# A decoder layer with three token mixers: where the substitution starts, which banks the state updates use, and how the dense pieces are dealt

## The chip, the cores and the metric

The kernel runs on the 8 cores of one Trainium2 chip. Each core computes 64 of the 512 tokens of the output (for that it needs all tokens up to its own), and no core waits for another. The time is the device time of the slowest core in microseconds. One program of five instruction streams runs on each core: TensorE (PE, and PEld for its weight loads), VectorE (DVE), ScalarE (ACT), GpSimd (idle here) and SyncE (SP), which issues every DMA.

## The reference

```python
h = rms_norm(x, norm1_g)
gdn_qkv, gdn_z, gdn_a, gdn_b, sb_qkv, mem_q, gate_logits = split(h @ w_in)
# A: gated DeltaNet, chunks of 64, per head; lower = strict(kb @ k.T) * decay
t_inv = triangular_solve(eye + lower, eye, unit_diagonal=True)
u, w = t_inv @ vb, t_inv @ (kb * exp(gc))
for chunk in chunks:                       # the state is carried on
    v_new = u_i - w_i @ state
    o_i   = q_dec_i @ state + a_qk_i @ v_new
    state = state * g_last_i + k_dec_i.T @ v_new
# B: stick-breaking attention; C: softmax attention into mem
mix = sum(sigmoid(gate_i) * (branch_i @ W_br_i) for i in (gdn, sb, mem))
x = x + mix @ w_o
x = x + square(relu(rms_norm(x, norm2_g) @ w_up)) @ w_down
```

d_model is 1024, 4 heads of 128, 256 memory tokens, a feed-forward width of 4096, all in float32.

## The kernel before

**Weights.** They stream through SBUF in 77 units of 1 MB, in order, each into one of 16 slots (4 of ring, 7 of late_ring, 5 in mixers; the last 12 open when early data is done with). A planner gives each unit the slot that is free at the lowest count of finished pieces, and SyncE waits for that count (piece_done) or for a named signal (spread, mem_oT, o_sb, q_summed) before it issues the load (`load`, L588 to L594). The queue is in order, so a load that waits holds up all behind it. The last 45 units or so are: gate_gdn, the three branch projections br_sb, br_mem, br_gdn (2 units each), wo (4), then up0, up1, down0, up2, down1, up3, down2, down3 (4 each, units 45 to 76).

**Pieces.** A dense piece is the work on a unit or part of one. The gates, z and br_sb are cut into two pieces a unit, br_mem and the rest from br_gdn on into one. A gate or br_sb piece is two matmuls (the profile shows four records), about 1 us.

**Order.** `make_timeline` writes out one order that all engines follow, each with its own part of every step. The mixer part is a list `steps` of named steps, a list `FILLER` of dense pieces and attention steps, and a list `FILLED` that says how many fillers go ahead of each step. The steps: four gdn_gram (decay factors and key products of a pair of chunks, ending in the blocks to be inverted), spread, solve_rows (TensorE broadcasts the rows of the 16x16 diagonal blocks by matmuls into four banks in turn; ScalarE copies the even pairs of rows, VectorE the odd ones, L1274 and L1679), solve (15 steps of two operations on VectorE, L1688 and L1689, begun when all rows are there), then for each of four chunk pairs t: inv_T, inv_X, inv_P (block products that join the inverses from 16 to 64), gdn_kT and gdn_vT (transposes of keys and values), gdn_uw, gdn_read and gdn_update for two chunks each. Work for pair t+1 lies between the chunks of pair t: after gdn_update(t,0) come inv_P(t+1,0), gdn_kT(t+1), gdn_read(t,1), inv_X(t+1,1). inv_X and the transposes share bank pa[3]; inv_P's transposed product is in pac[2], which is in bank pa[2].

**The state.** gdn_update writes to `added`: one half to bank pa[2], the other to att[1], a bank that the two attentions have used. VectorE adds both to the state (L1730). Since pa[2] also holds inv_P's product, inv_P waits for g_state, and gdn_update waits until g_T's use of that bank is over (inv_T_ready).

**Masks.** In gdn_gram VectorE multiplies the decays by key norm and by a triangular mask, one operation a head on 64 columns (L1652). own_gram uses the last pair's masked decays for the core's own query chunk.

**After the mixers.** gdn_out normalises the DeltaNet output on VectorE, gdn_oT transposes it, and br_gdn, wo and the feed-forward part follow. br_gdn shares bank 0 with br_sb, wo shares bank 1 with br_mem.

Lines in the rows: L761 dense matmuls of the core's own tokens, L722 ysb, L735 osb, L919 mem_T, L928 mem_out, L784 inv_T, L778 inv_X and inv_P, L790 key and value transposes, L974 spread, L1024 and L1029 gdn_uw, L1042 gdn_read, L1063 and L1070 gdn_update, L1076 gdn_oT, L1693 and L1694 key products, L1715 and L1717 inv_P's subtractions, L1703 and L1709 the operands of the block products.

Of the kernel before, what the change touches and what calls it, by code (L numbers as in the profile page):

```python
# [10 lines left out]
P = 128  # L11
# [15 lines left out]
class Plan:  # L27


    def __init__(self, d_model, seq, n_mem, d_ff):  # L30
# [23 lines left out]
        self.own_stage("br_sb", 2, H, 0, parts=2)  # L54
        self.own_stage("br_mem", 2, H, 1)
        self.own_stage("br_gdn", 2, H, 0)
# [90 lines left out]
    def pieces_of(self, name):  # L147
# [10 lines left out]
          "ysb", "mem_scores", "ysb", "ysb", "ysb", "mem_norm", "ysb", "ysb", "mem_T", "ysb", "ysb", "mem_out", "osb", "osb",  # L158
          "z", "z", "z", "z", "sb_out", "own_gram", "gate_sb", "gate_sb", "q_sums", "gate_sb", "q_norms"] + \
    ["gate_sb"] * 5 + ["gate_gdn"] * 8 + ["br_sb"] * 4  # L160

FILLED = [
# [6 lines left out]
]  # L169


def make_timeline(plan):
# [12 lines left out]
    def dense_to(name, part=None):  # L185

        ends = plan.pieces_of(name)
        dense((ends[-1] if part is None else ends[4 * part + 3]) + 1 - placed[0])
# [82 lines left out]
    for t in range(TT):  # L271
        steps.append(("gdn_uw", t))
        ahead = [[("inv_T", t + 1)], [("inv_X", t + 1, 0)], [("inv_P", t + 1, 0), ("gdn_kT", t + 1)],
                 [("inv_X", t + 1, 1)], [("gdn_vT", t + 1), ("inv_P", t + 1, 1)]] if t + 1 < TT else [[]] * 5
        steps += ahead[0]
        for c in range(2):
            steps += [("gdn_read", t, c), *ahead[1 + 2 * c], ("gdn_update", t, c), *ahead[2 + 2 * c]]
# [9 lines left out]
    placed[0] = max(st[1] for st in timeline if st[0] == "dense") + 1  # L287
    dense_to("br_mem")
    step("gdn_oT")
# [15 lines left out]
def hybrid_layer_core(nc, plan, x, x_T, mem, mem_T, params, consts, stream, out):  # L305
# [10 lines left out]
    with ctx:  # L316
# [147 lines left out]
        def unit_ap(u, kts):  # L464
# [8 lines left out]
            factors_ready rk_ready q_scaled q_T_done q_T_ready sb_scored sb_scaled sb_abs sb_exp sb_ln sb_sp  # L473
            sb_after sb_summed sb_arg sb_weights sb_att y_ready o_sb_copied sb_oT o_sb spread_made row_bank_0 row_bank_1 blocks_ready
            mem_scored mem_max mem_exp mem_prob mem_T_done mem_probs_T mem_oT o_mem z_tanh g_bcast g_grams
# [35 lines left out]
        g_vnew = slab_G[:, 2, 0:2 * DH].rearrange("p (b d) -> p b d", b=2)  # L511
        added = [pa[2][:, 0:2 * DH].rearrange("p (b d) -> p b d", b=2), att[1][:, 0:2 * DH].rearrange("p (b d) -> p b d", b=2)]
        g_T, g_X = chunks_of(3, 0), chunks_of(3, 1)
# [128 lines left out]
        def _(pe):  # L642
# [157 lines left out]
            for what, *i in TIMELINE:  # L800
# [164 lines left out]
                elif what == "solve_rows":  # L965
# [3 lines left out]
                    for n in range(BLOCK // 2):  # L969
                        if n >= 4:  # L970
                            pe.wait_ge(S[f"row_bank_{n % 2}"], n // 2 - 1)
                        for r in range(2):
                            row = 2 * n + r
                            ins = pe.matmul(pa[n % 4][:, r * 256:(r + 1) * 256], spread[row // 4][:, row % 4, :], blocks,  # L974
                                            start=True, stop=True)
                        ins.then_inc(S["spread"], 1)
# [18 lines left out]
                elif what == "inv_P":  # L995
# [3 lines left out]
                    if n == 0:  # L999
                        if t:  # L1000
                            pe.wait_ge(S["g_state"], 2 * t - 1)
                        chunks(pac[2], g_Tt[t % 2], g_X).then_inc(S["inv_Pt_done"], 1)
# [48 lines left out]
                elif what == "gdn_update":  # L1051
                    t, c = i
                    pe.wait_ge(S["g_vnew"], 2 * t + c + 1)
                    if (t, c) != (TT - 1, 1):
                        if t + 1 < TT:

                            pe.wait_ge(S["inv_T_ready"], 2 * (t + 1) + c + 1)
                        if t + c == 0:
                            pe.wait_ge(S["q_norms"], 1)
                        for b in range(2):  # L1060
                            for a in range(2):
                                r = half_of(a)
                                ins = pe.matmul(added[a][:, b, :], conv_tile(0, t)[r, c, b, :], g_vnew[r, b, :],  # L1063
                                                start=True, stop=True)
                        ins.then_inc(S["g_upd"], 1)
                    else:
                        for b in range(2):
                            for a in range(2):
                                r = half_of(a)
                                ins = pe.matmul(pa[1][r, b * DH:(b + 1) * DH], g_at[r, b, :], g_vnew[r, b, :],  # L1070
                                                start=False, stop=True, skip_group_check=True)
                        ins.then_inc(S["g_o_sum"], 1)
# [34 lines left out]
        def _(act):  # L1107
# [85 lines left out]
            for what, *i in TIMELINE:  # L1193
# [77 lines left out]
                elif what == "solve_rows":  # L1271
                    for n in range(0, BLOCK // 2, 2):
                        act.wait_ge(S["spread"], n + 1)
                        act.activation(block_rows[:, 2 * n:2 * n + 2, :], pa[n % 4][:, :].rearrange("p (a n) -> p a n", a=2),  # L1274
                                       ACT.Copy).then_inc(S["row_bank_0"], 1)
                elif what == "q_T":
# [81 lines left out]
        def _(dve):  # L1358
# [103 lines left out]
            for what, *i in TIMELINE:  # L1462
# [176 lines left out]
                elif what == "gdn_gram":  # L1639
# [10 lines left out]
                    dve.wait_ge(S["g_decay"], t + 1)  # L1650
                    for h in range(H):
                        ins = dve.scalar_tensor_tensor(out=g_decayed[:, h, :], in0=g_decayed[:, h, :],  # L1652
                                                       scalar=k_norm[:, t, h:h + 1], in1=chunk_tri, op0=ALU.mult, op1=ALU.mult)
                    link(ins)
                    lower = g_lower[t]
# [11 lines left out]
                elif what == "own_gram":  # L1667
                    dve.wait_ge(S["own_gram"], 1)
                    dve.tensor_tensor(g_at, g_decayed[:, 2:4, :],
                                      att[1][:, QW:QW + 2 * TOK].rearrange("p (h t) -> p h t", h=2), ALU.mult)\  # L1670
# [4 lines left out]
                elif what == "solve_rows":  # L1675
                    dve.tensor_copy(solved, block_eye.unsqueeze(1).to_broadcast([P, TH, BLOCK]))
                    for n in range(1, BLOCK // 2, 2):
                        dve.wait_ge(S["spread"], n + 1)
                        link(dve.tensor_copy(block_rows[:, 2 * n:2 * n + 2, :],  # L1679
                                             pa[n % 4][:, :].rearrange("p (a n) -> p a n", a=2)))  # L1680
                        dve.sem_inc(S["row_bank_1"], 1)
                elif what == "solve":

                    dve.wait_ge(S["row_bank_0"], BLOCK // 4)
                    for r in range(BLOCK - 1):
                        row = block_rows[:, r, :].rearrange("p (th c) -> p th c", c=BLOCK)[:, :, r + 1:]
                        taken, later = solve_step[:, :, r + 1:], solved[:, :, r + 1:]
# [163 lines left out]
```

## Time and profile before

| | us |
|---|---|
| median of 3 runs | 344.36 (343.13 to 345.38) |
| the profiled execution's own time | 343.34 |
| its span, slowest core (2) | 341.5 |
| spans of the 8 cores | 338.9 to 341.5 |
| PE busy | 308.6 (90%) |
| DVE busy | 165.0 (48%) |
| ACT busy | 102.5 (30%) |
| DMA | 88.08 MB, mean 258 GB/s |

The span runs from the first to the last instruction of a core; 1.8 us lie around it. The mean granted TensorE clock of the cores is 0.992 to 1.000 of full speed.

### The profile page before, as it was taken

To read this page: it belongs to the slowest core of one execution; us is meant where nothing else is said; L and a number is where in the kernel's file an instruction comes from. 1 tells how busy PE (TensorE), PEld (TensorE's weight loads), DVE (VectorE), ACT (ScalarE), POOL (GpSimd) and SP (SyncE) were. 2 spreads that over 40 slices of the span, in tenths; PEclk is the share of its full clock that TensorE was granted. 3 is DMA by queue.
4 is the path that set the end of the run, shared out by engine and by line. 5 is a ranking of instruction groups with operands and counts; after the bars stand their busy time and mean duration, and the time that the engine had idled before them with its cause. 6 is when DMAs were issued, how large, how long until landed. Compare 5 with 4: busy or idle time off the path is not lost.

```text
span 341.5 us, 5327 instructions; the slowest of 8 cores (338.9 to 341.5 us)
## 1 busy us (share of the span) xinstructions
PE 308.6 (90%) x2182; PEld 188.1 (55%) x2182; DVE 165.0 (48%) x413; ACT 102.5 (30%) x186; POOL 0.2 (0%) x4
## 2 busy tenths in 40 slices
PE   0999999899999989989999997888987899999974
PEld 0788876466555766668887555555532333333321
DVE  1553236685889687985667445363343111010100
ACT  3556702718442583333531220212210001010100
POOL 0000000000000000000000000000000000000000
PEclk9999999999999999999999999999998999999999
DMA  7999993163769999279228999985269999999992
GB/s 137 333 292 333 336 357 111 35 219 117 244 214 278 335 347 332 97 248 282 88 81 281 317 329 338 343 289 186 87 243 314 320 340 337 348 337 344 340 347 60
DMA packets 14088, 88.08 MB, mean 258 GB/s; under 512 B 1648, under 2 KB 1648, under 8 KB 4720
## 3 DMA queue, kind: packets, MB, share of 16 engines
q1 hardware_dynamic: 14064, 87.75, 77.1%
q8 instruction: 17, 0.28, 0.3%
q14 instruction: 7, 0.06, 0.1%
HBM read 87.48 MB, written 0.26 MB: 257 GB/s over the span
## 4 chain that ended last, share of the span: by engine, by line
PE 65%; DVE 18%; DMA 11%; issue 3%; ACT 2%; SPq 0%; DVEq 0%; ACTq 0%
PE dense L761 18%; DMA ring<-in_stream 11%; PE dense L645 6%; PE dense L647 6%; PE dense L646 6%; PE mixer L778 4%; PE dense L663 2%; PE mixer L761 2%; PE mixer L974 2%; PE dense L722 2%; PE dense L710 2%; DVE w_lo L1456 2%; PE mixer L790 1%; DVE slab_G L1688 1%; DVE slab_G L1689 1%
## 5 line engine op out<-in xcount | busy, mean ns | idle before, releaser
L645 PE MATMUL dense<-hT,w_hi 128*128 128x512 f32 x88 | 35.4, 402 | 1.4 <-DVE mixers L1394 1.4
L646 PE MATMUL dense<-hT,w_hi 128*128 128x512 f32 x88 | 34.3, 390 | 0.0
L647 PE MATMUL dense<-hT,w_lo 128*128 128x512 f32 x88 | 34.3, 390 | 0.0
L1456 DVE TENSOR_TENSOR w_lo<-ring,w_hi 128x1024 fp32r<-128x1024 f32 x15 | 18.4, 1223 | 22.0 <-ACT w_hi L1137 21.9
L761 PE MATMUL dense<-late_ring,slab_G 128*64 128x512 f32 x120 | 27.0, 594 | 0.3 <-DVE slab_G L1748 0.3
L761 PE MATMUL dense<-mixers,slab_G 128*64 128x512 f32 x96 | 22.6, 595 | 2.0 <-DMA mixers<-in_stream 2.0
L645 PEld LDWEIGHTS dense<-hT,w_hi 128*128 128x128 f32 x88 | 16.5, 188 | 9.9 <-issue 4.3
L1137 ACT ACTIVATE w_hi<-ring 128x1024 fp32r<-128x1024 f32 (+1 forms) x16 | 16.0, 1007 | 9.2 <-DMA ring<-in_stream 6.9
L647 PEld LDWEIGHTS dense<-hT,w_lo 128*128 128x128 f32 x88 | 16.5, 188 | 3.6
L646 PEld LDWEIGHTS dense<-hT,w_hi 128*128 128x128 f32 x88 | 16.5, 188 | 3.5 <-issue 0.2
L778 PE MATMUL mixer<-slab_G 64*64 64x64 f32 x320 | 12.8, 222 | 6.2 <-DVE conv_kv L1694 3.1
L1539 DVE SCALAR_TENSOR_TENSOR conv_kv<-mixers,small,conv_kv 128x512 f32<-128x512 f32 x24 | 17.6, 749 | 0.6
L761 PEld LDWEIGHTS dense<-late_ring,slab_G 128*64 128x64 f32 x120 | 8.7, 137 | 16.4 <-issue 16.4
L761 PE MATMUL dense<-ring,slab_G 128*64 128x512 f32 x72 | 17.2, 599 | 0.6 <-DMA ring<-in_stream 0.6
L778 PEld LDWEIGHTS mixer<-slab_G 64*64 64x64 f32 x320 | 10.8, 134 | 11.2 <-issue 10.3
L761 PEld LDWEIGHTS dense<-mixers,slab_G 128*64 128x64 f32 x96 | 6.7, 137 | 15.8 <-issue 12.1
L663 PE MATMUL dense<-hT,w_hi 128*128 128x512 f32 x16 | 6.1, 542 | 8.4 <-ACT w_hi L1126 8.4
L1759 DVE COPY slab_G<-mixer 128x256 f32<-128x256 f32 x4 | 1.7, 425 | 24.5 <-PE mixer L1103 24.5
L761 PE MATMUL mixer<-ring,h_own 128*64 128x512 f32 x56 | 13.5, 602 | 0.0
L645 PE MATMUL dense<-w_hi,memT 128*128 128x512 f32 x32 | 13.4, 419 | 0.0
L646 PE MATMUL dense<-w_lo,memT 128*128 128x512 f32 x32 | 12.6, 395 | 0.0
L647 PE MATMUL dense<-w_hi,memT 128*128 128x512 f32 x32 | 12.6, 395 | 0.0
(292 smaller groups left out, 491.4 us busy)
## 6 DMA issues: line engine op xcount, KB each, us to landing
ring<-in_stream SPq DMA_DIRECT2D x30, 1024.0 KB, 10.5
late_ring<-in_stream SPq DMA_DIRECT2D x25, 1024.0 KB, 14.0
mixers<-in_stream SPq DMA_DIRECT2D x17, 1024.0 KB, 12.2
ring<-in_stream SPq DMA_DIRECT2D x4, 512.0 KB, 11.0
slab_G<-in_x SPq DMA_DIRECT2D x2, 1024.0 KB, 19.8
mixers<-in_x_T SPq DMA_DIRECT2D x3, 512.0 KB, 9.7
mixers<-in_mem_T SPq DMA_DIRECT2D x1, 1024.0 KB, 24.0
slab_G<-in_mem SPq DMA_DIRECT2D x1, 1024.0 KB, 26.7
```

What stands on the lines that cost most here:

```text
L645: pe.matmul(dst, lhs[0], rhs[0], start=first, stop=False)
L646: pe.matmul(dst, lhs[0], rhs[1], start=False, stop=False)
L647: return pe.matmul(dst, lhs[1], rhs[0], start=False, stop=last)
L663: ins = pe.matmul(banks[j][:, :], w[:, j * P:(j + 1) * P], a, start=k + part == 0, stop=False)
L710: ins = pe.matmul(bank[0:QIN, :], h_own[:, kt, :], unit_ap(p["units"][0], p["kts"])[:, k, :], start=kt == 0, stop=kt == KT - 1)
L722: ins = pe.matmul(bank[:, m % 2 * QW:(m % 2 + 1) * QW], tokens, sb_att[:, j, :], start=j == 0, stop=j == TT - 1)
L761: ins = pe.matmul(bank[half_rows(half), 0:n], a, w[:, k, half * n:(half + 1) * n], start=first, stop=last)
L778: ins = pe.matmul(dst[r, n, :], lhs[r, n, :], rhs[r, n, :], start=True, stop=True)
L974: ins = pe.matmul(pa[n % 4][:, r * 256:(r + 1) * 256], spread[row // 4][:, row % 4, :], blocks, start=True, stop=True)
L1137: act.activation(high, raw, ACT.Copy).then_inc(S["high"], 1)
L1456: dve.tensor_tensor(low, raw, high.bitcast(F32), ALU.subtract).then_inc(S["low"], 1)
L1539: ins = dve.scalar_tensor_tensor(out=y, in0=earlier, scalar=conv_c[:, CONV - 1 - tap, H + c:H + c + 1], in1=y, op0=ALU.mult, op1=ALU.add)
```

## The change

- solve_rows: ScalarE copies all eight pairs of rows, and each copy raises one semaphore (rows_copied). VectorE begins its substitution when the first pair is there and waits for a further pair at every second row.
- The state updates go to the banks att[0] and att[1] (`added`). inv_P no longer waits for the state, gdn_update no longer waits for inv_T_ready; the first update waits for o_sb beside q_norms.
- For pairs 1 to 3 gdn_kT stands ahead of inv_P(t+1,0) instead of behind it.
- gdn_gram: one product with the key norm on all heads without the mask (the later block and join masks are triangular anyway); own_gram applies the mask to its own half.
- br_mem is cut into two pieces a unit. FILLER and FILLED are dealt anew: both osb and two z pieces go behind inv_T(0), own_gram, sb_out, q_sums and q_norms stand among the z pieces, 2 instead of 4 br_sb pieces are among the fillers, one more filler stands ahead of the last gdn_read, and before gdn_oT now come the rest of br_sb and all but one piece of br_mem.

```diff
-        self.own_stage("br_mem", 2, H, 1)
+        self.own_stage("br_mem", 2, H, 1, parts=2)
...
-          "z", "z", "z", "z", "sb_out", "own_gram", "gate_sb", "gate_sb", "q_sums", "gate_sb", "q_norms"] + \
-    ["gate_sb"] * 5 + ["gate_gdn"] * 8 + ["br_sb"] * 4
+          "z", "own_gram", "z", "sb_out", "z", "q_sums", "z", "q_norms"] + ["gate_sb"] * 8 + ["gate_gdn"] * 8 + ["br_sb"] * 2
...
-    1, 0, 8, 1, 1, 1, 2, 1, 2,
+    1, 0, 4, 1, 1, 1, 2, 2, 2,
...
-    1, 1, 1, 0, 2,
+    1, 1, 1, 1, 2,
...
-        ahead = [[("inv_T", t + 1)], [("inv_X", t + 1, 0)], [("inv_P", t + 1, 0), ("gdn_kT", t + 1)],
+        ahead = [[("inv_T", t + 1)], [("inv_X", t + 1, 0)], [("gdn_kT", t + 1), ("inv_P", t + 1, 0)],
...
-    dense_to("br_mem")
+    dense(plan.pieces_of("br_mem")[-1] - placed[0])
...
-        added = [pa[2][:, 0:2 * DH].rearrange("p (b d) -> p b d", b=2), att[1][:, 0:2 * DH].rearrange("p (b d) -> p b d", b=2)]
+        added = [p[:, 0:2 * DH].rearrange("p (b d) -> p b d", b=2) for p in att]
...
-                            pe.wait_ge(S[f"row_bank_{n % 2}"], n // 2 - 1)
+                            pe.wait_ge(S["rows_copied"], n - 3)
...
                     if n == 0:
-                        if t:
-                            pe.wait_ge(S["g_state"], 2 * t - 1)
                         chunks(pac[2], g_Tt[t % 2], g_X).then_inc(S["inv_Pt_done"], 1)
...
-                        if t + 1 < TT:
-
-                            pe.wait_ge(S["inv_T_ready"], 2 * (t + 1) + c + 1)
                         if t + c == 0:
                             pe.wait_ge(S["q_norms"], 1)
+                            pe.wait_ge(S["o_sb"], 1)
...
-                    for n in range(0, BLOCK // 2, 2):
+                    for n in range(BLOCK // 2):
                         act.wait_ge(S["spread"], n + 1)
                         act.activation(block_rows[:, 2 * n:2 * n + 2, :], pa[n % 4][:, :].rearrange("p (a n) -> p a n", a=2),
-                                       ACT.Copy).then_inc(S["row_bank_0"], 1)
+                                       ACT.Copy).then_inc(S["rows_copied"], 1)
...
-                    for h in range(H):
-                        ins = dve.scalar_tensor_tensor(out=g_decayed[:, h, :], in0=g_decayed[:, h, :],
-                                                       scalar=k_norm[:, t, h:h + 1], in1=chunk_tri, op0=ALU.mult, op1=ALU.mult)
-                    link(ins)
+                    link(dve.tensor_tensor(g_decayed, g_decayed, per_head(k_norm[:, t, :], CHUNK), ALU.mult))
...
+                    own = g_decayed[:, 2:4, :]
+                    link(dve.tensor_tensor(own, own, chunk_tri.unsqueeze(1).to_broadcast([P, 2, CHUNK]), ALU.mult))
...
-                    for n in range(1, BLOCK // 2, 2):
-                        dve.wait_ge(S["spread"], n + 1)
-                        link(dve.tensor_copy(block_rows[:, 2 * n:2 * n + 2, :],
-                                             pa[n % 4][:, :].rearrange("p (a n) -> p a n", a=2)))
-                        dve.sem_inc(S["row_bank_1"], 1)
...
-                    dve.wait_ge(S["row_bank_0"], BLOCK // 4)
                     for r in range(BLOCK - 1):
+                        if r % 2 == 0:
+                            dve.wait_ge(S["rows_copied"], r // 2 + 1)
```

## Rows read from the trace of the kernel before

**Rows 1.** The chain of waits, its end: start us, us, what.

```profile
305.30 30.12 DMA ring<-in_stream
...
335.46 1.96 PE dense L761 x8
```

**Rows 2.** Windows: PE, PEld, DVE, ACT, POOL busy us, clock, DMA share, GB/s.

```profile
182.00:228.00 46.00, 41.04 (x576) 26.70 (x572) 23.52 (x70) 8.35 (x22) 0.00 (x0) 1.00 0.99 331
228.00:256.00 28.00, 25.18 (x298) 14.95 (x294) 11.42 (x29) 4.99 (x13) 0.00 (x0) 1.00 0.47 170
256.00:276.00 20.00, 16.03 (x66) 5.37 (x64) 6.40 (x19) 1.97 (x5) 0.00 (x0) 0.91 0.99 314
276.00:334.00 58.00, 56.02 (x264) 19.22 (x262) 4.79 (x10) 3.93 (x8) 0.00 (x0) 1.00 0.99 342
...
232.00:234.00 2.00, 2.00 (x30) 1.24 (x28) 0.68 (x1) 0.70 (x3) 0.00 (x0) 1.00 0.96 377
...
258.40:267.00 8.60, 6.56 (x24) 2.35 (x24) 2.77 (x6) 0.86 (x2) 0.00 (x0) 0.80 1.01 296
```

**Rows 3.** Timeline of SyncE's queue: start us, us, line, tiles, count.

```profile
204.83 15.38 SPq L594 DMA_DIRECT2D late_ring<-in_stream  x3
229.30 0.33 SPq L594 DMA_DIRECT2D mixers<-in_stream  x1
...
244.35 0.33 SPq L594 DMA_DIRECT2D mixers<-in_stream  x1
```

**Rows 4.** Timeline around the solve: start us, us, ..., [idle before <-releaser].

```profile
167.87 7.17 PE L974 MATMUL mixer<-slab_G,mixers 128*128 128x256 f32 x32 [0.26 <-DVEq L1666]
...
169.04 0.60 ACT L1274 ACTIVATE slab_G<-mixer 128x512 f32<-128x512 f32 x1 [0.55 <-PE mixer L974]
...
175.92 0.41 DVE L1688 TENSOR_TENSOR slab_G<-slab_G 128x240 f32<-128x240 f32 x1
...
180.60 1.97 PE L735 MATMUL dense<-ring,late_ring 128*64 128x128 f32 x32
...
185.75 0.42 DVE L1703 TENSOR_TENSOR slab_G<-slab_G,const 128x256 f32<-128x256 f32 x1
...
186.23 0.68 PE L784 MATMUL mixer<-const,slab_G 64*64 64x64 f32 x16 [0.19 <-DVE slab_G L1703]
...
201.04 0.68 PE L784 MATMUL mixer<-const,slab_G 64*64 64x64 f32 x16 [0.32 <-DVE slab_G L1703]
```

**Rows 5.** Timeline of the first middle cycle, of three alike.

```profile
204.72 0.37 PE L1063 MATMUL mixer<-slab_G,conv_kv 64*128 64x128 f32 x1
...
205.56 0.42 DVE L1730 TENSOR_TENSOR slab_G<-slab_G,mixer 128x256 f32<-128x256 f32 x1 [1.64 <-PE dense L1063]
...
206.45 1.15 PE L778 MATMUL mixer<-slab_G 64*64 64x64 f32 x32 [1.01 <-DVE slab_G L1730]
207.53 0.66 PE L790 MATMUL mixer<-const,conv_kv 128*128 128x128 f32 x4
...
208.23 0.69 DVE L1693 TENSOR_TENSOR slab_G<-mixer,small 128x512 f32<-128x512 f32 x1 [0.17 <-PE mixer L790]
208.84 0.68 DVE L1694 TENSOR_TENSOR conv_kv<-mixer,small 128x512 f32<-128x512 f32 x1
...
209.66 0.68 PE L778 MATMUL mixer<-slab_G 64*64 64x64 f32 x16 [0.89 <-DVE conv_kv L1694]
```

**Rows 6.** Timeline around the first gram and memk_T.

```profile
133.35 0.87 DVE L1652 SCALAR_TENSOR_TENSOR slab_G<-slab_G,small,const 128x64 f32<-128x64 f32 x4 [0.48 <-ACT slab_G L1318]
...
148.15 0.63 PE L768 MATMUL dense<-const,mixers 128*128 128x128 f32 x4 [1.53 <-ACT mixers L1219]
```

**Rows 7.** Timeline at the end of the mixers.

```profile
250.24 0.66 PE L1042 MATMUL mixer<-slab_G 128*64 128x128 f32 x8 [0.92 <-DVE slab_G L1730]
...
258.33 0.44 PE L1076 MATMUL mixer<-const,slab_G 128*128 128x128 f32 x2 [1.12 <-DVE slab_G L1742]
...
259.49 3.09 PE L761 MATMUL dense<-ring,o_T_gdn 128*64 128x512 f32 x8 [0.72 <-ACT o_T_gdn L1343]
```

More of the change, by code:

```diff
@@ L473, in hybrid_layer_core @@
             factors_ready rk_ready q_scaled q_T_done q_T_ready sb_scored sb_scaled sb_abs sb_exp sb_ln sb_sp
-            sb_after sb_summed sb_arg sb_weights sb_att y_ready o_sb_copied sb_oT o_sb spread_made row_bank_0 row_bank_1 blocks_ready
+            sb_after sb_summed sb_arg sb_weights sb_att y_ready o_sb_copied sb_oT o_sb spread_made rows_copied blocks_ready
             mem_scored mem_max mem_exp mem_prob mem_T_done mem_probs_T mem_oT o_mem z_tanh g_bcast g_grams
@@ L1668, in _ @@
                     dve.wait_ge(S["own_gram"], 1)
-                    dve.tensor_tensor(g_at, g_decayed[:, 2:4, :],
+                    own = g_decayed[:, 2:4, :]
+                    link(dve.tensor_tensor(own, own, chunk_tri.unsqueeze(1).to_broadcast([P, 2, CHUNK]), ALU.mult))
+                    dve.tensor_tensor(g_at, own,
                                       att[1][:, QW:QW + 2 * TOK].rearrange("p (h t) -> p h t", h=2), ALU.mult)\
@@ L1675, in _ @@
                 elif what == "solve_rows":
-                    dve.tensor_copy(solved, block_eye.unsqueeze(1).to_broadcast([P, TH, BLOCK]))
-                    for n in range(1, BLOCK // 2, 2):
-                        dve.wait_ge(S["spread"], n + 1)
-                        link(dve.tensor_copy(block_rows[:, 2 * n:2 * n + 2, :],
-                                             pa[n % 4][:, :].rearrange("p (a n) -> p a n", a=2)))
-                        dve.sem_inc(S["row_bank_1"], 1)
+                    link(dve.tensor_copy(solved, block_eye.unsqueeze(1).to_broadcast([P, TH, BLOCK])))
                 elif what == "solve":
-                    dve.wait_ge(S["row_bank_0"], BLOCK // 4)
                     for r in range(BLOCK - 1):
+                        if r % 2 == 0:
+                            dve.wait_ge(S["rows_copied"], r // 2 + 1)
                         row = block_rows[:, r, :].rearrange("p (th c) -> p th c", c=BLOCK)[:, :, r + 1:]
```

## The prediction

> **What bounds the kernel now.** I read the views from the end backwards. The chain of waits ends in one transfer: the last weight unit is issued at 305.3 us, lands 30 us later, and TensorE needs 2 us for it [rows 1]. A load that spends 30 us in the queue says that the queue is long, so the second view is the windows [rows 2]. From 276 to 334 the DMA engines are 99% busy at 342 GB/s, and from 256 to 276 they are as busy at 314 GB/s. From 228 to 256 they are only 47% busy. So the end is set by bytes: whatever is still to move when the queue last fills, divided by the rate. The third view is SyncE's own queue [rows 3]. Its loads wait for TensorE to finish pieces that free slots, and until 205 us the loads come faster than they are served (331 GB/s, 99% busy from 182 to 228). Then they are spaced by TensorE's mixer phase, one unit per two pieces. Rule for this kernel: the time of the end is the moment from which the queue never runs dry again, plus the bytes left. TensorE's own lateness matters through the moments at which it frees slots.
>
> The fourth view is the timeline of the mixer phase. The substitution on VectorE runs from 175.92 to 185.7 us [rows 4]; TensorE covers it completely with mem_T, ysb, mem_out, osb and z (181 to 186 us, idle 0.19 us). In the three middle chunk cycles TensorE stands idle about 1.9 us each [rows 5].
>
> **1. Masks by one product (gdn_gram).** Four VectorE operations on 64 columns take 0.87 us; a product on 128x256 takes 0.42 [rows 4, 6]. Saving 0.45 us per gram. For the first gram it lies on the chain to the 1.53 us wait of memk_T at 148.15 [rows 6], so TensorE gains about 0.45; the last gram's saves the 0.26 us idle ahead of the spread [rows 4]. Sum: the spread starts 0.7 us earlier, at 167.15. Bounds 0 and 0.9. The mask of the query's own half is a new product on 128 columns in own_gram; it takes at most the 0.42 us of 256 columns [rows 4]. VectorE makes it while TensorE does a z piece, so I cost it at nothing; 0.4 us if that cover is gone.
>
> **2. Substitution on the first rows.** ScalarE now takes all 8 row pairs. One copy is 0.60 us against 0.87 us in which TensorE makes a pair (7.0 us for 8), so it keeps pace and the spread is not stretched [rows 4]. VectorE drops four copies and starts 1.83 us after the spread (ScalarE's first copy is ready 1.77 after) instead of 8.05. Two rows of the solve cost it 1.7 us against 0.87 per pair made, so it never waits for rows again. The solve takes 9.83 us and the first block product's operand 0.42: ready 12.1 us after the spread's start, 179.3. TensorE does spread, mem_T, ysb, ysb, mem_out in 12.73 us [rows 4], so inv_T 0 starts at 179.9 instead of 186.23 and the solve is covered with 0.6 to spare. This is not a gain of 6.3: the two osb and two z pieces (5.6 us) now come later.
>
> **3. Pieces dealt anew.** From inv_T 0 to inv_T 1 TensorE now has 2 osb, 4 z and 1 gate_sb piece in place of 2 z and 4 gate_sb. Adding durations in order (0.61 inv_T, 1.8 osb, 0.6 key transpose, 1.74 osb, 0.6 X, 1.0 z, 0.6 value transpose, 0.3 own gram, 1.0 z, 1.1 P, 0.45 sb_out, 1.0 z, 0.6 X, 0.3 q_sums, 1.0 z, 0.6 P, 1.0 gate_sb, 2.1 u and w) (spacings of starts in the timeline of before) gives 16.4 us; VectorE's q_norms (14 small operations behind the last P, 2.9 us) lets inv_T 1's operand end only at +16.8. So inv_T 1 starts at 196.7 against 201.04 [rows 4]: 4.3 us earlier, of which about 2.9 is three gate_sb pieces not yet done. Those are paid later: one ahead of the last read, where TensorE idles 0.92 us waiting for the state [rows 7], two behind the last update, where it idles 1.12 us before gdn_oT [rows 7]. A half of br_mem moves behind gdn_oT into 0.72 us of idle; it overhangs by 0.2.
>
> **4. The cycle.** Before, the update starts at 204.72; P waits for the state (1.01 us), the key transpose and the read follow, then X waits for VectorE's two key products and starts at 209.66: 4.94 us [rows 5]. Now, from the update's start: key transpose at 0.65, P at 1.24, read at 2.32, TensorE free at 2.9. VectorE: state additions 0.84 and 1.18, key products 1.52 and 2.13 (spacing 0.61), g_T's subtraction 2.74 to 3.16; X at 3.25. So 1.69 us less, three times: 5.1 us; 0.35 us of the wait stays, now for the subtraction. The read's scaling of the state (0.69) ends at 4.3, before the next addition at 5.7: hidden. The waits for o_sb and q_norms are met before 200 us. Bounds: 0 (if a state addition or key product is slower out of the other bank) and 1.9, all the idle there is. I take 1.69, since each duration is a row.
>
> Sum for TensorE: 4.3 + 5.1 = 9.4 us earlier at the last update and at gdn_oT (258.33 becomes 248.9), 9.2 at br_gdn.
>
> **5. What the DMA queue makes of it.** The slots are dealt in order of the piece count that frees them. Units 45 to 52 (up0, up1) keep counts 95, 97 ... 109; counts of the z, sb_out and q_sums frees shift by two or three, among units that are queued anyway. But a count is reached later in the chain now. With the times above the issues are, before and after: unit 45 204.8, 211.7; unit 47 220, 225.1; unit 48 229.3, 232.0; unit 49 234.9, 237.9; unit 50 244.35, 240.9; unit 51 248.7, 243.5; unit 52 253.1, 246.0; unit 54 257.3, 250.3. From unit 50 on the queue is fed faster than 3.1 us a unit, and unit 49, issued at 237.9, lands just as unit 50 can begin. A unit's bytes start some 2 us after its issue (unit 48, issued at 229.3, shows in the window from 232 [rows 2, 3]). So the queue never runs dry from 239.9 us on, with 28 units (49 to 76), 29.36 MB. At the rates of the rows, 20 us at 314 GB/s (6.28 MB) and the rest at 342: 239.9 + 20 + 67.5 = 327.4 us. The same account of before: from 256 us 6.28 + 19.8 MB end at 334.0. So 6.6 us less of the 9.2 arrive; TensorE waits for transfers over the last four or five units, where before it waited some 2.5 us.
>
> The Trainium skill, HBM Reference, Specifications, puts a core's share at about 358 GB/s when both cores of a domain stream. The rows show 342, 4% under it; by the page's figure the 29.36 MB would take 82.0 us and end at 321.9, and then TensorE's own path would set the end, which is rival (a).
>
> The tail behind the last landing is unchanged. Span 341.5 - 6.6 = 334.9; the profiled execution's own time 343.3 - 6.6 = 336.7. The median shown is 1.0 above it, which would make 337.7. I take 337.2.
>
> **Rivals.** (a) All of it arrives: 9.2 us, 334.1. For it: if the queue is served at 342 GB/s from the start it ends at 325.7, 8.3 less, and TensorE's clock, granted at 0.80 on the mean from 258.4 to 267 after the idle around gdn_oT, may stay up; a br_gdn unit takes 3.09 us there against 1.8 elsewhere [rows 2, 7], so two are worth up to 2. TensorE's path alone would let the transfers end at 334.0 - 9.2 = 324.8, so the 29.36 MB would have to move at 346 GB/s. Against: no stretch longer than 10 us shows that, and clock and idle lie behind the point where the queue is full. (b) Half: the cycle keeps its length because some operation out of the attentions' banks or VectorE's order makes up the wait. Then unit 49 is issued 5.1 later, at 243.0, and the end is 332.5: 1.5 us less, 341.8; with half of the cycle's gain 339.3. (c) No change: early rows don't help since the solve was covered, and the bytes set the end. For it: PE was 100% busy beside the solve. Against: the queue is half idle from 228 to 256, so bytes can move earlier. It needs the release of unit 49 to slip to about 244. (d) Slower, by the transfers: three gate_sb pieces come later, so units 45 to 49 are released 3 to 7 us later than before while the queue is then served without a gap. If the rate in that stretch is that of 256 to 276 throughout, 29.36 MB take 93.5 us and end at 333.4, still even. It turns slower below 312 GB/s, and at 296 GB/s, which 258.4 to 267 shows [rows 2], it ends at 339.1: 5 us more, 348.4. Against: two long stretches show 331 and 342.
>
> **How the numbers follow.** Forecast, 335 to 339.5: 0.63. (a) 0.10. (b) 0.13, most of it still over 1% under. (c) 0.08. (d) 0.06. One per cent (3.4 us) is about what this measurement can tell. Faster 0.83, same 0.11, slower 0.06. The range reaches from (a) to the end of (b): 333.5 to 341.5.
>
> **What would show it.** Right: VectorE's first step of the solve 1.8 us after the spread starts; inv_T 0 near 180; P without a wait and X 3.3 us behind the update; gdn_oT near 249; DMA share near 1 from 240 on; a longer wait of TensorE at the very end. Wrong: a spread longer than 7.2 us (ScalarE late), cycles of 15 us, a DMA rate under 314 GB/s from 240 on, or idle DMA after 243.

## The result, and the profile after

| | before | after |
|---|---|---|
| median, us | 343.75 (342.37 to 345.38, 4 runs) | 338.85 (337.58 to 340.23, 4 runs) |
| ratio | | 0.9851, 95% interval 0.9814 to 0.9887 |
| the profiled execution's own time | 343.34 | 337.58 |
| its span, slowest core | 341.5 (core 2) | 335.8 (core 7) |
| mean of the 8 spans | 340.2 | 334.0 |

A second series gave a ratio of 0.9833 (0.9799 to 0.9868). The kernel is faster by 1.5 to 1.7%, 5 to 6 us. Forecast were 337.2 us, 7.2 under the median shown before; the median measured is 338.85, inside the range of 335 to 339.5. In some executions the cores of one die show a lower granted clock and the time is some per cent longer, so medians and ratios here are of the others, and means over cores leave out those with a granted clock under 0.985. The rows below are of core 7 of the changed kernel, the slowest of its profiled execution; those of before are of core 2, the slowest there.

First the timeline around the solve, answering [rows 4]: start us, us, engine, line, tiles, idle before.

```profile
167.55 7.15 PE L973 MATMUL mixer<-slab_G,mixers 128*128 128x256 f32 x32
...
169.42 0.41 DVE L1678 TENSOR_TENSOR slab_G<-slab_G 128x240 f32<-128x240 f32 x1 [0.76 <-ACT slab_G L1269]
...
180.25 0.68 PE L783 MATMUL mixer<-const,slab_G 64*64 64x64 f32 x16
...
197.22 0.68 PE L783 MATMUL mixer<-const,slab_G 64*64 64x64 f32 x16 [0.44 <-DVE slab_G L1693]
```

The spread still takes 7.15 us, so ScalarE keeps pace alone. VectorE's first step stands 1.87 us behind the spread (8.05 before), and inv_T 0 begins with no wait at all, 12.7 us behind the spread's start instead of 18.4.

The first middle cycle, answering [rows 5]:

```profile
200.90 0.71 PE L1058 MATMUL dense<-slab_G,conv_kv 64*128 64x128 f32 x8
201.55 0.66 PE L789 MATMUL mixer<-const,conv_kv 128*128 128x128 f32 x4
202.13 1.15 PE L777 MATMUL mixer<-slab_G 64*64 64x64 f32 x32
...
204.07 0.68 PE L777 MATMUL mixer<-slab_G 64*64 64x64 f32 x16 [0.20 <-DVE slab_G L1705]
...
210.50 0.68 PE L783 MATMUL mixer<-const,slab_G 64*64 64x64 f32 x16
```

```profile
201.74 0.75 DVE L1720 TENSOR_TENSOR slab_G<-slab_G,dense 128x256 f32<-128x256 f32 x2 [1.64 <-PE dense L1058]
...
203.60 0.41 DVE L1705 TENSOR_TENSOR slab_G<-slab_G,mixer 128x256 f32<-128x256 f32 x1
```

From the update to X there are 3.17 us where there were 4.94. P has no wait left, and X waits 0.20 us for the subtraction (L1705) behind the key products. A cycle, from inv_T 1 to inv_T 2, is 210.50 - 197.22 = 13.28 us. Before it was 15.05, on core 2 from 201.04 [rows 4] to

```profile
216.10 0.68 PE L784 MATMUL mixer<-const,slab_G 64*64 64x64 f32 x16
```

The end of the mixers, answering [rows 7]:

```profile
249.12 0.44 PE L1071 MATMUL mixer<-const,slab_G 128*128 128x128 f32 x2 [0.19 <-DVE slab_G L1732]
...
250.40 3.60 PE L760 MATMUL dense<-late_ring,o_T_gdn 128*64 128x512 f32 x16
```

gdn_oT is 9.2 us earlier than in [rows 7]. Two units of br_gdn now take 3.60 us together, where one took 3.09: the clock stays at full speed behind an idle of 0.19 us. Before, with 1.12 and 0.72 us of idle around gdn_oT, it fell on three of the eight cores (1, 2 and 7: 3.04 to 3.41 us for the first unit) and not on the other five (1.94).

SyncE's queue, units 48, 49 and 50, then 53 with the three behind it (51 and 52 were issued at 243.94 and 246.39); after it the windows (PE, PEld, DVE, ACT, POOL, clock, DMA share, GB/s), answering [rows 3] and [rows 2]:

```profile
232.34 0.33 SPq L593 DMA_DIRECT2D mixers<-in_stream  x1
238.27 0.33 SPq L593 DMA_DIRECT2D ring<-in_stream  x1
241.22 0.33 SPq L593 DMA_DIRECT2D mixers<-in_stream  x1
...
248.11 6.26 SPq L593 DMA_DIRECT2D late_ring<-in_stream  x4
```

```profile
228.00:240.00 12.00, 11.81 (x156) 7.54 (x152) 5.58 (x12) 1.81 (x5) 0.00 (x0) 1.00 0.42 154
240.00:256.00 16.00, 14.47 (x86) 5.28 (x82) 7.91 (x26) 2.20 (x5) 0.00 (x0) 1.00 0.96 303
256.00:276.00 20.00, 19.19 (x91) 6.91 (x90) 2.53 (x7) 1.70 (x4) 0.00 (x0) 1.00 1.00 340
276.00:324.00 48.00, 43.17 (x200) 13.87 (x198) 3.77 (x7) 3.33 (x7) 0.00 (x0) 1.00 1.00 345
...
324.00:326.00 2.00, 1.39 (x8) 0.48 (x8) 0.00 (x0) 0.00 (x0) 0.00 (x0) 1.00 0.99 381
326.00:328.00 2.00, 1.30 (x8) 0.34 (x6) 0.00 (x0) 0.00 (x0) 0.00 (x0) 1.00 0.42 176
328.00:330.00 2.00, 1.46 (x8) 0.34 (x6) 0.00 (x0) 0.00 (x0) 0.00 (x0) 1.00 0.04 16
```

The DMA engines are full, or nearly (a share of 0.96 to 256 us), from 240 us, 16 us earlier than before, and stay so to 326. The end of the chain of waits, and TensorE's waits from 262 us on (us in total, times, longest):

```profile
297.94 31.73 DMA ring<-in_stream
...
329.72 1.96 PE dense L760 x8
```

```profile
PE dense L760 <- DMA late_ring<-in_stream: 2.8, 4, 1.1
PE dense L760 <- DMA ring<-in_stream: 2.0, 2, 1.5
PE dense L760 <- DMA mixers<-in_stream: 1.8, 2, 1.1
```

The same waits before:

```profile
PE dense L761 <- DMA mixers<-in_stream: 2.0, 2, 1.6
PE dense L761 <- DMA ring<-in_stream: 0.6, 1, 0.6
```

The last unit lands at 329.7 instead of 335.5 [rows 1]. TensorE, 9 us early at gdn_oT, waits 6.6 us for weights behind it, before 2.6 (on the mean of the eight cores 6.3 and 2.6). Here is the part of the gain that did not arrive.

### The profile page after: what moved, and what is told of

Its sections match the earlier page's. It is cut to its first block, busy times and chain, and to the rows that moved or that the text cites. A ratio compares the mean times of both kernels' runs of the same rounds, so it can differ in the third digit from the quotient of the medians.

```text
span 335.8 us, 5314 instructions; the slowest of 8 cores (332.6 to 335.8 us)
## 1 busy us (share of the span) xinstructions
PE 307.0 (91%) x2182; PEld 186.7 (56%) x2182; DVE 159.8 (48%) x398; ACT 104.5 (31%) x190; POOL 0.2 (0%) x4
## 4 chain that ended last, share of the span: by engine, by line
PE 69%; DVE 14%; DMA 11%; ACT 3%; issue 2%; SPq 0%; DVEq 0%; ACTq 0%
PE dense L760 20%; DMA ring<-in_stream 9%; PE dense L644 6%; PE dense L645 6%; PE dense L646 6%; PE dense L721 4%; PE dense L662 2%; PE mixer L777 2%; PE mixer L760 2%; PE dense L709 2%; PE mixer L973 2%; DVE w_lo L1451 2%; DMA mixers<-in_x_T 2%; PE dense L1058 1%; DVE conv_kv L1534 1%
## 5 line engine op out<-in xcount | busy, mean ns | idle before, releaser
L1451 DVE TENSOR_TENSOR w_lo<-ring,w_hi 128x1024 fp32r<-128x1024 f32 x15 | 18.4, 1224 | 24.0 <-ACT w_hi L1132 23.9
L760 PE MATMUL dense<-late_ring,slab_G 128*64 128x512 f32 x112 | 25.5, 596 | 3.1 <-DMA late_ring<-in_stream 2.8
L760 PE MATMUL dense<-ring,slab_G 128*64 128x512 f32 x80 | 19.2, 600 | 2.0 <-DMA ring<-in_stream 2.0
L760 PEld LDWEIGHTS dense<-late_ring,slab_G 128*64 128x64 f32 x112 | 7.9, 137 | 19.1 <-issue 13.3
## 6 DMA issues: line engine op xcount, KB each, us to landing
slab_G<-in_x SPq DMA_DIRECT2D x2, 1024.0 KB, 23.7
```

Source lines behind the costliest of these rows:

```text
L760: ins = pe.matmul(bank[half_rows(half), 0:n], a, w[:, k, half * n:(half + 1) * n], start=first, stop=last)
L1451: dve.tensor_tensor(low, raw, high.bitcast(F32), ALU.subtract).then_inc(S["low"], 1)
```

## The experiments

**How they are read.** The cores differ by up to 5 us in when the spread starts, also from run to run of one kernel, and all of this change but the masks lies behind it. So two distances are taken from the trace of each kernel, as means over its cores: from the start of the spread to gdn_oT, which is TensorE's path, and to the matmuls on the last unit, which is the end. Between them stands what the DMA engines moved from 30 us ahead of the spread's start to 110 us behind it, when the queue has been full for some time in every kernel. The times are medians, and mean spans of the cores over all executions (number of cores in brackets).

| kernel | spread to gdn_oT, us | MB moved by 110 us | spread to last unit, us | median; mean of the cores, us |
|---|---|---|---|---|
| before | 90.45 | 33.8 | 166.7 | series 1: 345.1; 341.0 (82) |
| after | 81.6 | 35.9 | 161.6 | 339.6; 335.4 (48) |
| deal_undone | 84.85 | 35.9 | 162.2 | 338.6; 335.1 (44) |
| order_undone | 83.65 | 35.1 | 164.4 | 340.8; 337.5 (36) |
| banks_undone | 82.3 | 35.6 | 162.5 | 338.7; 335.4 (32) |
| before, series 2 and 3 | | | | 342.2 (26), 340.7 (52) |
| rows_only, 2 and 3 | 90.2 | 33.9, 33.9 | 167.8, 166.2 | 342.05 (26), 340.0 (20) |
| late_solve, 2 and 3 | 88.6 | 33.3, 33.5 | 170.6, 168.0 | 344.6 (14), 341.9 (15) |
| light_before, 2 | 90.4 | 33.8 | 163.6 | 337.8 (24) |
| light_after, 2 | 81.6 | 35.8 | 154.6 | 327.9 (20) |
| order_front, 3 | 81.2 | 36.2 | 160.5 | 333.7 (30) |
| order_front3, 3 | 82.1 | 36.4 | 160.1 | 333.4 (20) |

The first distance agrees within 0.05 us among the cores of one kernel (0.2 in banks_undone), the bytes within 0.1 to 0.3 MB (standard deviation), the second distance only within 1 to 3 us. The spans of single cores have a standard deviation of 0.9 to 1.8 us, so of the core means differences under some 0.7 us tell nothing. Each series ran on a chip of its own. The last units came more slowly on that of series 2 (338 GB/s from 110 to 156 us in rows_only, 344 in series 3): the same two kernels end 1.6 and 2.6 us later there, while the bytes moved by 110 us are the same. The bytes can be compared between series, the ends only with care.

**The changed kernel again.**

> The changed kernel itself, as the measure for the others of this series. Both theories: about 5 us under the kernel before (ratio 0.985), gdn_oT at 249.1 us, DMA share near 1 from 240 us on.

Ratio 0.9833 (0.9799 to 0.9868) in the series that the next three share; gdn_oT stands 81.6 us behind the spread, as in the first profile.

**The dealing undone.** FILLER and FILLED of before, all else changed (br_mem in two pieces and the pieces ahead of gdn_oT too):

```diff
-          "z", "own_gram", "z", "sb_out", "z", "q_sums", "z", "q_norms"] + ["gate_sb"] * 8 + ["gate_gdn"] * 8 + ["br_sb"] * 2
+          "z", "z", "z", "z", "sb_out", "own_gram", "gate_sb", "gate_sb", "q_sums", "gate_sb", "q_norms"] + \
+    ["gate_sb"] * 5 + ["gate_gdn"] * 8 + ["br_sb"] * 4
-    1, 0, 4, 1, 1, 1, 2, 2, 2,
+    1, 0, 8, 1, 1, 1, 2, 1, 2,
-    1, 1, 1, 1, 2,
+    1, 1, 1, 0, 2,
```

> The changed kernel with the old FILLER and FILLED lists. TensorE: inv_T 0 at 185.8 instead of 180.25, inv_T 1 at 200.6 instead of 197.2, cycles of 13.3 us as in the changed kernel, gdn_oT at 252.5, 3.4 us later than in the changed kernel. Theory (bytes left when the queue last fills set the end): units 45 to 49 are released 4 to 7 us earlier than in the changed kernel and units 53 and 54 later, and the account of the queue gives the same end within 0.5 us; the changed kernel's time, with TensorE waiting about 3 us less at the end. Rival (TensorE's own path sets the end): 3.4 us slower than the changed kernel, ratio 0.995 to the kernel before.

Ratio 0.9809 (0.9782 to 0.9836), no worse than the whole change. The timeline of core 3, TensorE, then SyncE's units 49 and 52:

```profile
165.97 7.16 PE L974 MATMUL mixer<-slab_G,mixers 128*128 128x256 f32 x32
184.06 0.68 PE L784 MATMUL mixer<-const,slab_G 64*64 64x64 f32 x16
...
250.83 0.44 PE L1072 MATMUL mixer<-const,slab_G 128*128 128x128 f32 x2 [1.97 <-DVE slab_G L1733]
```

```profile
229.20 0.33 SPq L594 DMA_DIRECT2D ring<-in_stream  x1
...
245.59 0.33 SPq L594 DMA_DIRECT2D mixers<-in_stream  x1
```

inv_T 0 is back at 18.1 us behind the spread, and gdn_oT is 3.3 us later than in the changed kernel, yet the last unit comes only 0.6 us later. Put in the changed kernel's phase (its spread is 1.6 us later), unit 49 is issued at 230.8 instead of 238.3 and unit 52 at 247.2 instead of 246.4: the old dealing finishes its slot-freeing pieces early and so gives the DMA engines work that the new one holds back. By 72 us behind the spread's start they have moved 24.8 MB against 23.7 of the changed kernel, by 110 us both 35.9. Early rows and the new dealing together bring 3.3 us on TensorE and nothing at the end. TensorE waits 3.6 us for weights behind gdn_oT on the mean of the cores, where in the changed kernel it waits 6.3, about the 3 us less that were expected.

**The order undone.** P ahead of the key transpose again, the banks kept.

```diff
-        ahead = [[("inv_T", t + 1)], [("inv_X", t + 1, 0)], [("gdn_kT", t + 1), ("inv_P", t + 1, 0)],
+        ahead = [[("inv_T", t + 1)], [("inv_X", t + 1, 0)], [("inv_P", t + 1, 0), ("gdn_kT", t + 1)],
```

> The changed kernel with inv_P(t+1,0) ahead of gdn_kT again, state updates still in the attentions' banks. Theory: P no longer waits, but VectorE's key products come last; from update to X 3.8 us (before 4.94, changed kernel 3.17), three times 0.63, so gdn_oT and the release of unit 49 are 1.9 us later, and the end 1.9 us later than in the changed kernel (ratio 0.990 to before). Rival (the order is what gives the cycle, the banks nothing): 4.9 us a cycle part, 5.3 us later, no gain over before in the cycle.

Ratio 0.9873 (0.985 to 0.9897), 1.4 us slower than the changed kernel by the ratios and 2.1 by the core means; the last unit stands 2.8 us later behind the spread. From update to X there are 3.86 us (3.8 expected), and X waits for the key products, as before. The timeline of core 4, inv_T, X and the next inv_T:

```profile
195.15 0.68 PE L783 MATMUL mixer<-const,slab_G 64*64 64x64 f32 x16 [0.44 <-DVE slab_G L1693]
...
202.68 0.68 PE L777 MATMUL mixer<-slab_G 64*64 64x64 f32 x16 [0.88 <-DVE conv_kv L1684]
...
209.11 0.68 PE L783 MATMUL mixer<-const,slab_G 64*64 64x64 f32 x16
```

The cycle is 13.96 us. The banks without the order take 1.09 of the 1.77 by which the whole change shortens it.

**The banks undone.** The state updates in pa[2] and att[1], both waits back, the key transpose kept ahead.

```diff
-        added = [p[:, 0:2 * DH].rearrange("p (b d) -> p b d", b=2) for p in att]
+        added = [pa[2][:, 0:2 * DH].rearrange("p (b d) -> p b d", b=2), att[1][:, 0:2 * DH].rearrange("p (b d) -> p b d", b=2)]
+                        if t:
+                            pe.wait_ge(S["g_state"], 2 * t - 1)
+                        if t + 1 < TT:
+                            pe.wait_ge(S["inv_T_ready"], 2 * (t + 1) + c + 1)
```

> The changed kernel with one half of the update in pa[2] again and its two waits back, key transposes still ahead. Theory: the wait for the state now runs beside the key transpose (0.6 us of it hidden) and the subtraction is what X waits for anyway; from update to X 3.4 us instead of 3.17, so 0.6 us later in all, ratio 0.987 to before, hardly to be told from the changed kernel. Rival (the banks are what the gain needs): P waits the full 1.0 us, 1 us a cycle, 3 us later, ratio 0.994.

Ratio 0.9811 (0.9788 to 0.9834), not to be told from the changed kernel; by the distances its end is 0.9 us later. P waits 0.43 us for the state (core 0):

```profile
195.43 0.68 PE L783 MATMUL mixer<-const,slab_G 64*64 64x64 f32 x16 [0.44 <-DVE slab_G L1697]
...
200.83 1.15 PE L777 MATMUL mixer<-slab_G 64*64 64x64 f32 x32 [0.43 <-DVE slab_G L1724]
...
208.94 0.68 PE L783 MATMUL mixer<-const,slab_G 64*64 64x64 f32 x16
```

The cycle is 13.51 us: the order without the banks takes 1.54 of the 1.77, and the banks add 0.23. Each of the two hides for the most part the same wait, so 1.09 and 1.54 don't add up. No run undoes both.

**Only the early rows.** The kernel before with solve_rows and the solve's waits of the changed one.

```diff
-                    for n in range(0, BLOCK // 2, 2):
+                    for n in range(BLOCK // 2):
...
-                    dve.wait_ge(S["row_bank_0"], BLOCK // 4)
                     for r in range(BLOCK - 1):
+                        if r % 2 == 0:
+                            dve.wait_ge(S["rows_copied"], r // 2 + 1)
```

> The kernel before with the early substitution alone: ScalarE copies all rows, VectorE starts at the first pair. Theory: the solve ends at 179.7 instead of 185.7 us, but TensorE has mem_T, ysb, mem_out, osb and z ahead of inv_T 0 in its order, so inv_T 0 moves from 186.23 by 0.2 us at most and the time by 0.2 (ratio 0.999). Rival (the start of the substitution is what gives the gain): 4 to 6 us faster.

> The kernel before with nothing but the early first rows. Theory (TensorE's own list of pieces stands ahead of inv_T, so an earlier solve has nothing that waits for it): inv_T of the first pair 18.1 us behind the spread's start as before, and the time that of the kernel before within 0.5 us. Rival (the solve's start alone is worth its 5 us): 4 to 6 us faster.

0.2 us under the kernel before in the one series, 0.7 in the other: no gain, or nearly none. The timeline of core 5 in series 3: spread, inv_T 0, gdn_oT, then the last step of the solve.

```profile
167.29 7.17 PE L974 MATMUL mixer<-slab_G,mixers 128*128 128x256 f32 x32 [0.26 <-DVEq L1666]
...
185.38 0.68 PE L784 MATMUL mixer<-const,slab_G 64*64 64x64 f32 x16
...
257.47 0.44 PE L1076 MATMUL mixer<-const,slab_G 128*128 128x128 f32 x2 [1.11 <-DVE slab_G L1738]
```

```profile
178.75 0.19 DVE L1685 TENSOR_TENSOR slab_G<-slab_G 128x16 f32<-128x16 f32 x1
```

The solve ends 6.4 us ahead of inv_T 0, and TensorE, which has its own pieces to do until then, doesn't notice.

**The solve held back in the changed kernel.** VectorE waits for all eight pairs of rows.

```diff
-                            dve.wait_ge(S["rows_copied"], r // 2 + 1)
+                            dve.wait_ge(S["rows_copied"], BLOCK // 2 if r == 0 else r // 2 + 1)
```

> The changed kernel, but VectorE waits for all eight pairs of rows before its first step. Theory: inv_T 0 at 185.7 instead of 180.25, TensorE idle 5.5 us ahead of it, everything behind it 5.5 us later, unit 49 issued at 243.8, end 5.5 us later: as slow as the kernel before (ratio 1.0). Rival (the transfers at the end swallow it, or the moved pieces do): 0 to 3 us later than the changed kernel.

> The changed kernel with VectorE's solve held until all eight row pairs of the spread are written. Theory (the early rows move the end because the solve's start sets the path that decides when the last buffers come free): inv_T of the first pair at 185.9 us after 5.4 us of TensorE idle, the clock at half for some 3 us behind it, the reads of the scan and unit 49 seven microseconds later, and the end 6 to 7 us later than that of the changed kernel: a ratio to the kernel before of 1.00 to 1.005. Rival (the end is set by the transfers alone and the solve is covered): 0 to 3 us later than the changed kernel, a ratio of 0.985 to 0.993.

2.4 us slower than the kernel before in one series and 1.2 in the other; the changed kernel was 5.6 faster in its own, so the late rows cost it some 7 to 8 us. That is more than the 5.5 expected first, by what the clock took; the second expectation had it in. With the new dealing, then, the early rows are needed. The timeline of core 6 in series 3, and windows of the same:

```profile
185.45 1.12 PE L783 MATMUL mixer<-const,slab_G 64*64 64x64 f32 x16 [5.40 <-DVE slab_G L1693]
186.50 3.04 PE L734 MATMUL dense<-ring,late_ring 128*64 128x128 f32 x32
```

```profile
182.00:184.00 2.00, 0.00 (x0) 0.00 (x0) 1.76 (x8) 0.00 (x0) 0.00 (x0) 0.50 1.01 393
...
186.00:188.00 2.00, 2.00 (x26) 1.88 (x24) 0.06 (x1) 0.38 (x1) 0.00 (x0) 0.50 0.18 70
188.00:190.00 2.00, 2.00 (x26) 1.72 (x22) 0.00 (x0) 0.00 (x0) 0.00 (x0) 0.81 0.00 0
```

gdn_oT comes 7.0 us later than in the changed kernel, 5.5 of them by inv_T 0 and 1.5 behind it: in the idle the clock falls to 0.50 (1.2 GHz) and stays there for some 3 us of work; 32 matmuls take 3.04 us instead of 1.97.

**The transfers made light, before and after.** Of each of the last eight units only the first half of the columns is loaded (4.2 MB less in all), and the products of the other half use what the slot held before, so these two kernels show what TensorE's path alone would give at the end.

```diff
+                    cols = HALF if u >= len(UNITS) - 8 else unit["cols"]
+                    sp.dma_start(slot_ap[s][:, 0:cols], stream[u, :, 0:cols]).then_inc(landed[s], 16)
```

> The kernel before with only the first half of each of the last eight weight units loaded (down2 and down3; the second halves are computed with old data of the slot): 4.2 MB or 12.3 us of transfer less. Theory: TensorE's path sets the end, which it misses by 2.5 us in the kernel before: 2.5 us less than before (ratio 0.993), no wait for transfers at the end.

> The changed kernel with only the first half of each of the last eight weight units loaded, as in light_before. Theory: without the bytes TensorE's whole advance arrives: 6.6 us less than the changed kernel, span 329.2, and 9 to 10 us less than light_before, where the two whole kernels differ by 5.7 in the span. Rival (the transfers do not hold the gain back): light_after and light_before differ by 5 to 6 us like the whole kernels.

Core 1 of light_before, then of light_after, each with its spread and its last matmuls:

```profile
168.15 7.17 PE L975 MATMUL mixer<-slab_G,mixers 128*128 128x256 f32 x32 [0.26 <-DVEq L1667]
...
330.86 1.89 PE L762 MATMUL dense<-ring,slab_G 128*64 128x512 f32 x8
```

```profile
165.40 7.16 PE L974 MATMUL mixer<-slab_G,mixers 128*128 128x256 f32 x32
...
319.34 1.89 PE L761 MATMUL dense<-ring,slab_G 128*64 128x512 f32 x8
```

The cores' means are 9.9 us apart, where the whole kernels are 5.6 apart; by the distance from spread to last unit it is 9.0 against 5.1. In light_before TensorE waits for no transfer near the end, in light_after for 0.3 to 0.7 us on three of the four cores. So TensorE's gain is real and some 4 us of it are held back by bytes. Each light kernel came out faster than expected: light_before by 4.5 us against the kernel before in its series (3.1 by the distance, 2.5 expected), light_after at 327.9 (329.2 expected). For light_before part of that is likely the lower rate on the chip of series 2, where the transfers hold TensorE longer; no run shows it.

**Slots freed sooner.** Four gate pieces ahead of inv_T 1, fewer later (order_front); then also one more br_sb piece among the fillers (order_front3).

```diff
-    2, 0, 1, 0, 1, 0, 0, 0, 0, 1, 0, 0,
+    4, 2, 1, 0, 1, 0, 0, 0, 0, 1, 0, 0,
-    1, 0, 1, 0, 1, 0, 0, 0, 0, 1, 0, 0,
-    1, 0, 1, 0, 1, 0, 0, 0, 0, 1, 0, 0,
-    1, 1, 1, 1, 2,
+    1, 0, 0, 0, 1, 0, 0, 0, 0, 1, 0, 0,
+    1, 0, 0, 0, 1, 0, 0, 0, 0, 1, 0, 0,
+    1, 0, 1, 1, 1,
```

> The changed kernel with the gate's pieces dealt differently: four of them ahead of inv_T of the second pair (one less before the reads of pairs 1, 2 and 3 and the last update). gdn_oT at 248.7 us. Theory (the end is set by when the late units are issued, which is when buffers come free): unit 49 issued at 233.7 us, unit 50 at 239.9, the end 1.4 us earlier than that of the changed kernel. Rival (TensorE's path up to gdn_oT sets the end): 0.4 us earlier or nothing.

> As the other dealing, with the third output piece among the fillers as well and the piece ahead of the read of pair 1 put back. gdn_oT at 249.6 us with about 1 us of idle ahead of it. Theory (issue times set the end): unit 49 issued at 229.9 us, unit 50 at 237.6, 51 at 242.6, 52 at 245.7, and the end 1.9 us earlier than that of the changed kernel. Rival (TensorE's path sets the end): 0.5 us later than the changed kernel.

7.0 and 7.3 us under the kernel before in their series, against 5.55 of the changed kernel in its own: 1.5 and 1.8 more (1.4 and 1.9 expected). The last unit stands 1.1 and 1.5 us nearer the spread. In order_front3, core 7 (spread at 166.00), unit 49 and gdn_oT:

```profile
228.23 0.33 SPq L593 DMA_DIRECT2D ring<-in_stream  x1
```

```profile
248.07 0.44 PE L1071 MATMUL mixer<-const,slab_G 128*128 128x128 f32 x2 [1.05 <-DVE slab_G L1732]
```

Its gdn_oT is 0.5 us later behind the spread than that of the changed kernel, its end 1.5 us earlier; unit 49 is issued 62.2 us behind the spread, as expected, against 70.7. That speaks for the account by release times and against the one by TensorE's path. As no series held these two beside the changed kernel, that their time beats its time is likely and not shown; both beat the kernel before by far more than the scatter.

**The bytes set the end.** The column of bytes puts all kernels on one scale. Against the changed kernel they have moved this much more or less by 110 us, and at the 344 GB/s that the windows show from there on it is worth: before 2.0 MB less, 5.9 us (5.1 measured by the last distance); order_undone 0.8 less, 2.2 us (2.8); banks_undone 0.3 less, 0.8 us (0.9); deal_undone the same (0.6); order_front 0.3 more, 1.0 us (1.1); order_front3 0.5 more, 1.6 us (1.5); late_solve, series 3, 2.4 less, 7.0 us (6.4). TensorE's path up to gdn_oT ranks them otherwise: deal_undone is 3.3 us late there and loses nothing, order_undone 2.1 late and loses 2.8.

## Why the prediction came out as it did, point by point

- **What bounds the kernel:** held. The full DMA engines set the end before and after; TensorE's waits for weights grew from 2.6 to 6.6 us, and the light pair puts what is held back at some 4 us. The Trainium skill (HBM Reference, Specifications) gives about 358 GB/s as the share of a core when both cores of a domain stream. It was not reached: the best long window shows 345, 4% less.
- **Masks:** forecast at 0.7 us, measured at 0.87. From the first gram's key products to the spread TensorE takes 37.3 us before and 36.4 after, on all eight cores within 0.04, and TensorE's order is the same there; the wait of memk_T fell from 1.53 to 1.09 us. The start of the spread on the clock of the trace (0.3 us earlier on core 7 than in [rows 4]) tells nothing, as the cores differ by more. No run tried the masks by themselves, so that they are worth the same at the end is not shown.
- **The rows:** held to 0.1 us (first step 1.87 us behind the spread, 1.83 forecast; inv_T 0 12.70 us behind it, 12.75 forecast). The rival that the solve was covered is true of the kernel before. The answer to it, that the bytes can move earlier, held for the cycle and not for the early rows: with the pieces moved they still bring nothing at the end (deal_undone).
- **The dealing:** the TensorE term held (inv_T 1 29.7 us behind the spread, 29.55 forecast). What it is worth at the end was not asked of it alone, and it stands in the sum as a gain of the change; deal_undone shows that it frees unit 49 seven microseconds later, and that its 3.3 us are gone at the end.
- **The cycle:** 1.69 us forecast, 1.77 measured, three times. With the order and the banks in, and the dealing and (by its cover) the early rows without effect at the end, it stands for nearly all of the gain behind the spread. That is by subtraction: what is left in deal_undone beside it are the two pieces of br_mem and those ahead of gdn_oT, which no run undoes. The order is the larger part, 1.54 us a cycle by itself.
- **The sum for TensorE:** 9.4 us at gdn_oT, 9.2 measured between the two cores shown. Counted on each core from the first gram it is 9.7: masks 0.9, rows and dealing 3.5, cycles 5.3.
- **The queue:** unit 49 at 238.27 (237.9 forecast), 50 at 241.22 (240.9), 52 at 246.39 (246.0); never dry from 240 us, or nearly so (a share of 0.73 from 242 to 244 us is the least). The term that was mis-sized is the end of the account: 29.36 MB in 87.5 us, with the landing at 327.4, and 6.6 us less. On core 7 it took until 329.7. Up to 324 us the account comes out: 28.2 MB, and the forecast had 28.2 by then. In part that is luck. The first 20 us from 239.9 ran at 308 GB/s where 314 were put, which the prediction had named as a sign of being wrong, and the rest at 344 where 342 were put, and the two cancel. The last 1.2 MB took 5.7 us instead of 3.4, with a busy share of the 16 DMA engines of 0.42, then 0.04, before the unit was in. The kernel before has that tail too, shown here by its core 2:

```profile
332.00:334.00 2.00, 1.03 (x6) 0.46 (x8) 0.00 (x0) 0.00 (x0) 0.00 (x0) 1.00 0.69 283
334.00:336.00 2.00, 1.45 (x10) 0.28 (x8) 0.00 (x0) 0.00 (x0) 0.00 (x0) 1.00 0.05 20
```

  There the account ended at 334.0 and the unit landed at 335.5, 1.5 us late against 2.3 here. The tails were taken to cancel, and differ by 0.8 to 0.9 us: the distance from 6.6 to the 5.7 that the slowest spans show (and from the 336.7 forecast for the profiled execution to its 337.6). The mean over the eight cores' spans fell by 6.2, so which core is slowest matters as much, and series 1 gives 5.6.
- **Rivals.** (a) All of it arrives: the light pair says that it would with fewer bytes. Its argument on the clock came true (3.60 us for two br_gdn units, clock 1.00 from 256 to 276), but on three of the eight cores alone, as the other five had kept the clock before, and the full queue lies behind it, as was said against it. (b) The cycle keeps its length: no, 13.28. (c) Unit 49 slips to 244: no. (d) A rate near 296 GB/s: the full windows show 303 (240 to 256 us), 340 and 345. Its premise, three gate_sb pieces that come later and hold units back, is what deal_undone found, at 3.3 us of TensorE's gain and not as a loss.

## What to carry to other kernels

When a full queue of transfers sets the end, price a new order of work by when each buffer comes free, apart from what it does to the engine's own path: an order that shortens the path and frees the buffers late can be worth nothing. Within a wait of two engines on each other, look at what could start ahead of the waiting instruction: moving the key transposes ahead of the paired products took most of the wait without a new buffer. And measure parts that enable each other alone, together and one without the other: the early rows alone gave nothing, the new dealing without them cost 7 to 8 us against the changed kernel, and both together gave TensorE 3.3 us and the end nothing.

## What the runs showed of the hardware that was not expected

An idle of 5.4 us on TensorE cost 1.5 us more than itself: the granted clock fell to 0.50 in it and came back only some 3 us into the work. Around a far shorter one it can fall too: with 1.12 and 0.72 us of idle and 0.44 us of matmuls between them it fell on three of the eight cores of the kernel before, where two br_gdn units took 5.3 us instead of 3.7, and not on the other five.

The paths of the cores from the spread to gdn_oT agree within 0.05 us, but their ends scatter by 1.8 us in the changed kernel (160.8 to 162.6 us behind the spread), where all cores kept the clock around gdn_oT and then wait for transfers: the scatter most likely comes in with the transfers. It is not the only source. In light_before, where no transfer holds TensorE, cores 0 and 2 end 1.7 us behind cores 1 and 3, by that fall of the clock.

The last megabyte of a core comes in slowly: in the last 4 us before it was there the busy share of the DMA engines was 0.42, then 0.04.
